# Nine conditioning pieces moved from the gaps between blocks into the token mixing

### What does this kernel compute?

```python
sc, scc = jax.nn.silu(c), jax.nn.silu(c_ctx)
for l in range(DEPTH):                                # DEPTH = 2
    m_lat = (sc @ w_mod[l] + b_mod[l]).reshape(n_b, N_MOD, 1, D_MODEL)   # w_mod[l]: 1024 x 9216
    m_ctx = (scc @ w_mod[l] + b_mod[l]).reshape(N_MOD, 1, D_MODEL)
    ...
    h = half_ffn(h, ml[0], ml[1], ml[2], g[0], g[1], ffn1_w1[l], ffn1_w3[l], ffn1_w2[l])
    ul = modulate(h, g[2], ml[3], ml[4])
    y_lat, y_ctx = token_mixing(ul, uc, ...)          # MLA, window attention, gated DeltaNet, Mamba-2
    h = h + ml[5] * rms_norm(y_lat, g[3])
    h = half_ffn(h, ml[6], ml[7], ml[8], g[4], g[5], ffn2_w1[l], ffn2_w3[l], ffn2_w2[l])
    # the context stream hc likewise, with mc, up to the last layer's mixing
```

### Which lines change?

Layer 0's three gaps (before the input projection, before the second FFN, and before layer 1's first FFN) no longer hold three pieces each. Layer 0's mixing takes 36 pieces in place of 27: 16 in the attention (was 15), 16 in the levels (was 8, so now one at every place, product and turn of the last at the same place), 4 in the scan as before. The amount of weights and of products is the same.

```diff
-    MOD_PLAN = {("start", 0): 2, ("start1", 0): 1, ("spare", 0): 5, ("ffn0", 0): 8, ("ffn1", 0): 4, ("gap0", 0): 3, ("mix", 0): 27, ("gap1", 0): 3,
-                ("gap2", 0): 3, ("mix", 1): 16}
+    MOD_PLAN = {("start", 0): 2, ("start1", 0): 1, ("spare", 0): 5, ("ffn0", 0): 8, ("ffn1", 0): 4, ("mix", 0): 36, ("mix", 1): 16}
...
-    MIX_PIECES = ((15, 8, 4, 0), (4, 8, 4, 0))
+    MIX_PIECES = ((16, 16, 4, 0), (4, 8, 4, 0))
...
-            after_place = {(0, 0): ("gap0", 0), (0, 1): ("gap2", 0), (1, 0): ("mix", 1)}
+            after_place = {(0, 0): ("mix", 0), (0, 1): ("mix", 1), (1, 0): ("mix", 1)}
```

### What did one profiled run look like?

One profiled execution on the slowest core, in us unless ns is written; L12 is line 12 of the kernel. 1 busy time (PEld: TensorE's weight loads), 2 busy tenths in 40 slices (PEclk: granted clock), 3 DMA queues, 4 the chain that ended last, 5 costly groups with the idle time before them and its releaser, 6 DMA issues.

```text
span 2193.6 us, 30298 instructions
## 1 busy us (share of the span) xinstructions
PE 2061.9 (94%) x12745; PEld 1714.0 (78%) x12745; DVE 979.2 (45%) x1466; ACT 790.9 (36%) x1251; POOL 214.3 (10%) x346
## 2 busy tenths in 40 slices
PE   5999999899989989999999899999989997897998
PEld 4778888787855788888888788888869774687997
DVE  4322322566286575332332533233264648555554
ACT  4222322454345335221222522132254434334443
POOL 0000000200024441000000200000020012611000
PEclk9999999899999999999999899999988998998999
DMA  9653452243236514523422262253221322616762
GB/s 296 171 156 122 117 171 87 77 137 98 63 103 213 184 40 116 154 97 88 132 96 87 66 165 87 78 135 101 100 74 56 115 51 77 194 54 177 190 202 108
DMA packets 341224, 265.22 MB, mean 121 GB/s; under 512 B 34250, under 2 KB 324320, under 8 KB 341088
## 3 DMA queue, kind: packets, MB, share of 16 engines
q1 hardware_dynamic: 341088, 263.28, 40.2%
HBM read 262.15 MB, written 1.10 MB: 120 GB/s over the span
## 4 chain that ended last, share of the span: by engine, by line
PE 82%; DVE 10%; ACT 4%; issue 1%; SPq 1%; DMA 1%; POOL 1%; DVEq 0%; ACTq 0%; POOLq 0%
PE bank L986 24%; PE bank L987 23%; PE bank L988 23%; PE bank L951 2%; PE bank L1403 1%; DVE mlaw L2656 1%; DVE arena L2663 1%; DVE xT L2418 1%; DVE small L2684 1%; PE bank L1541 1%; PE bank L971 1%; ACT arena L1757 1%; SPq L720 1%; PE bank L1512 0%; PE bank L1306 0%
## 5 line engine op out<-in xcount | busy, mean ns | idle before, releaser
L986 PE MATMUL bank<-uh,wh 128*128 128x512 f32 (+1 forms) x1440 | 521.8, 362 | 2.7 <-DVE ul L2358 2.7
L987 PE MATMUL bank<-ul,wh 128*128 128x512 f32 (+1 forms) x1440 | 519.4, 361 | 0.0
L988 PE MATMUL bank<-uh,wl 128*128 128x512 f32 (+1 forms) x1440 | 519.1, 360 | 0.0
L2281 DVE TENSOR_TENSOR wl<-ring,wh 128x2048 fp32r<-128x2048 f32 (+1 forms) x139 | 310.1, 2231 | 420.6 <-ACT wh L1739 420.6
L1739 ACT ACTIVATE wh<-ring 128x2048 fp32r<-128x2048 f32 (+1 forms) x144 | 267.6, 1859 | 329.8 <-PE bank L988 306.5
L986 PEld LDWEIGHTS bank<-uh,wh 128*128 128x128 f32 x1440 | 275.0, 191 | 47.4 <-issue 7.9
L988 PEld LDWEIGHTS bank<-uh,wl 128*128 128x128 f32 x1440 | 274.8, 191 | 40.6
L987 PEld LDWEIGHTS bank<-ul,wh 128*128 128x128 f32 x1440 | 274.9, 191 | 39.3
L986 PE MATMUL bank<-wh,hh 128*128 128x512 f32 x528 | 205.6, 389 | 0.0
L988 PE MATMUL bank<-wh,hl 128*128 128x512 f32 x528 | 205.5, 389 | 0.0
L987 PE MATMUL bank<-wl,hh 128*128 128x512 f32 x528 | 205.5, 389 | 0.0
(11 more groups left out here) (369 smaller groups left out, 3087.3 us busy)
## 6 DMA issues: line engine op xcount, KB each, us to landing
ring<-in_ffn_w_dram SPq DMA_DIRECT2D x256, 512.0 KB, 5.1
ring<-in_w_mod_dram SPq DMA_DIRECT2D x134, 512.0 KB, 4.6
ring<-in_w_in_dram SPq DMA_DIRECT2D x40, 512.0 KB, 4.5
ring<-in_w_out_dram SPq DMA_DIRECT2D x16, 512.0 KB, 4.5
arena<-in_w_mod_dram SPq DMA_DIRECT2D x10, 512.0 KB, 8.9
ring<-in_ffn_w_dram SPq DMA_DIRECT2D x16, 256.0 KB, 2.9
mlaw<-gate_lines SPq DMA_DIRECT2D x12, 256.0 KB, 4.6
ring<-in_w_in_dram SPq DMA_DIRECT2D x4, 544.0 KB, 5.3
```

What stands on the lines that cost most here:

```text
L986: pe.matmul(bank, w_hi, x_hi, start=first, stop=False)
L987: pe.matmul(bank, w_hi, x_lo, start=False, stop=False)
L988: return pe.matmul(bank, w_lo, x_hi, start=False, stop=last)
L2281: TT(low[:, b, 0:floats], at, high[:, b, 0:floats].bitcast(F32), ALU.subtract).then_inc(wl_ready, 1)
```

### How fast was the old version?

| | |
|---|---|
| median of 3 runs | 2193.51 us (2191.08 to 2196.1) |
| profiled execution, its own time | 2195.39 us |
| its span in the trace | 2193.6 us |
| TensorE matmuls (PE), busy | 2061.9 us (94%) |
| VectorE (DVE) / ScalarE (ACT) / GpSimd (POOL), busy | 979.2 / 790.9 / 214.3 us |
| read from HBM | 262.15 MB, 120 GB/s over the span |
| the chain that ended last, by engine | PE 82%, DVE 10%, ACT 4%, issue 1%, DMA 1% |

### What happened to the run time?

The edit hardly moved the run time (+0.41%).

| | before | after |
|---|---|---|
| median of 5 runs each | 2193.51 us (2191.08 to 2196.1) | 2203.45 us (2200.15 to 2205.32) |
| ratio | | 1.0041, 95% interval 1.003 to 1.0052 |
| profiled execution, its own time | 2195.39 us | 2200.15 us |
| its span | 2193.6 us | 2198.4 us |

The change makes the kernel 9.9 us (0.41%) slower. The profiled execution after is the fastest of its five and only 4.8 us over the one before, so the other half of the difference has to be looked for in a second trace; that is the first experiment.

The account below looks back on a forecast made before the run. TensorE was taken to bound the places touched, but transfers to hold up the levels: 11.5 us gained from three gaps against levels ending 15 to 20 us later, sum +3.5 to +8.5 us; 2199 us, range 2189 to 2207.

Parts of the forecast that it names:

- ninth piece: Layer 0's attention: one more piece beside the first pair should cost at most 1 us.
- The estimate: Levels: at a DMA share of one the transfers make about 320 GB/s, or 3.3 us a piece of 1.05 MB.
- a gap's price of 3.84 us: Layer 0's three gaps: three products, row copy and turn, 878.57 to 882.41, cost 3.84 us each; three removed give 11.5 us.
- 2 to 4 us: Whole change: the gain by TensorE alone, before counting that the levels must be fed by transfers.
- The other side: Levels: transfers keep up, TensorE still bounds, they grow only 8 us, time 2190 us; faster by over 0.2%: 0.09.

Follow-up runs that it names:

- the first experiment: The changed kernel run once more with no edit, beside 17 runs of the kernel before: 2203.14 us, ratio 1.0047 (1.0035 to 1.0059).

### Why was the prediction right, and which terms were off?

A piece is 1.05 MB of the modulation's weights, loaded through the ring of four buffers and used by one product on TensorE; the levels are the stretch of layer 0's token mixing with 16 places for a product. The forecast was 2199 us and slower, by this sum: three gaps taken out give 11.5 us, and the levels end 15 to 20 us later because the ring can't feed a product at every place. A ninth piece beside the attention was to cost at most 1 us, which the sum left out. Measured was 2203.45 us, ratio 1.0041 (1.003 to 1.0052): the direction and the cause are right, the size is 9.9 us and not 5.5. Times between fixed marks of the traces, in us:

| stretch | forecast | before | changed kernel, two executions | sixteen products, eight loads |
|---|---|---|---|---|
| first gap, projection and attention | -3.8, and up to +1 | 262.2 | 264.4 / 264.6 | 264.5 |
| levels | +15 to +20 | 30.0 | 44.8 / 45.9 | 36.9 |
| scan and output projection | 0 | 124.7 | 124.6 / 126.1 | 124.7 |
| FFN with the second gap | -3.8 | 379.0 | 375.0 / 374.0 | 374.1 |
| FFN with the third gap | -3.8 | 373.6 | 369.8 / 369.2 | 369.3 |

- **The main cause: the levels became bound by transfers.** They took 44.8 and 45.9 us against 30.0. With the products kept but eight of the sixteen loads left out they took 36.9 us, and the kernel 2194.33 us, level with before (1.0004, 0.9996 to 1.0013), 8.8 us under the changed kernel. So of the 15 to 16 us the eight loads make 8 to 9 and the eight products 7, and without the loads' part the change would have lost nothing. With the loads kept and seven eighths of eight products left out the levels took 47.4 us, no less than in the changed kernel, though at a lower granted clock (0.86 for 1.00).
- **The rate was forecast well.** The estimate, 231 to 262 GB/s at a DMA share of 0.73 to 0.81 scaled up to about 320 GB/s, met 324 and 320 GB/s as the mean of the levels. Where the DMA engines rest at no time it is about 348 GB/s, and a piece takes 3.0 us. The levels landed at the low end of the forecast: 14.8 and 15.9 us of 15 to 20. The Trainium skill's page "DMA: Bandwidth & Descriptors" (Specifications) gives about 358 GB/s as the HBM limit of a core; the trace's steady 339 to 354 GB/s lies just under that, but single slices of 1.15 us read up to 377 GB/s, and no run here shows what sets the rate.
- **The term that was off: a gap's price of 3.84 us, taken three times to make 11.5 us.** One gap was priced in its place, behind the norm of an FFN, and that price carried over to all three. It held for the two before FFNs (3.8 to 5.0 us in the two executions). The gap before layer 0's projection gave nothing in the end: its products had covered TensorE's wait for VectorE's split of the second input piece, which itself waits for GpSimd's clearing of the convolution's padding, and that for TensorE's matmuls of the first input piece, so it could not start earlier. Without them TensorE idled 2.6 us and so went on only 1.1 us earlier than before, counted from the start of the split, and it came out of the wait at 1.2 GHz, which took the 1.1 us back and more. With matmuls of the same size put back there, without load or turn, the clock stayed up and the stretch took 261.5 us in place of 264.4 and 264.6. Up to the attention's scores the changed kernel was 0.2 and 0.5 us behind the kernel before and not 3.8 us ahead: about 4 us, nearly all that the sum lacked. In the first execution that holds although the kernel before lost about 1.6 us to a second fall of the clock, near 562 us, that this execution did not have. The other misses, below, about cancel against the levels' low end; that they do is luck.
- **The ninth piece in the attention was priced too low.** From the attention's first scores to its last pair 67.0 us passed in both executions of the changed kernel and 65.0 before: 2 us for one product that was to cost at most 1. Of these, 1.2 us lie in the first half, where the extra product stands. The rest, 0.75 us, lies behind a wait of TensorE of 2 us on VectorE that both kernels have: there the granted clock fell to 0.50 in both executions of the changed kernel (window 666 to 668 us in the first: 0.50) and stayed at 1.00 before. Why it fell in one kernel and not in the other was not tried. The prediction's "2 to 4 us" that TensorE alone would gain also leaves this piece out: 11.5 us less 8, 1.3 and up to 1 is 1.2 to 2.2 us.
- **The other side did not come.** That the transfers keep up, the levels grow by only 8 us and the time is 2190 us is nearly the run with half of the loads left out: its levels grew by 7 us, but it took 2194.33 us, since the first gap gave nothing even then and the ninth piece cost its 2 us.
- **The two good gaps gave more in most executions** (4.3 to 5.1 us in all but the first trace after) than the 3.84 us read from one; where the rest lies is open.

### What carries over to other kernels?

Price a moved load in two currencies, engine time and transfer time: here a stretch with a DMA share of 0.78 became full with eight pieces more, and they cost 8 to 9 us beyond their work on TensorE. Price each place that loses work by what stands right behind it: work that fills a wait costs little there, and taking it out may give the wait back and cost some clock as well.

### What did the runs show of the hardware that was not expected?

- A wait of 2.6 us on TensorE behind work at full clock was followed by matmuls of 128x512 at 0.43 us where 0.23 us is usual; the granted clock over 446 to 456 us was 0.66 and 0.83 in the two executions of the changed kernel, and 1.00 where the wait was filled. The Trainium skill's page "TensorE: Matmul & The Clock Gate" (What's actually happening) says that being throttled is the default and that activity releases it; the run with the filled gap agrees.
- A wait does not decide it alone. Behind a wait of 2 us in layer 0's attention the granted clock stayed at 1.00 before and fell to 0.50 in the changed kernel; and near 562 us it fell to 0.50 in the kernel before, in the second execution of the changed kernel and with half of the loads, with TensorE busy throughout by the profile, while in the other three traces it stayed at 1.00.
- Less work on TensorE did not only fail to help in a stretch bound by transfers: with seven eighths of eight products left out the granted clock of the levels fell from 1.00 to 0.86, and the kernel took 2205.4 us against 2203.14 us, a difference within the spread of the runs.
- The DMA share read 1.01 and 1.02 over the levels of the changed kernel: the profile's share can pass one, and is then read as full.
